# A two-layer encoder trunk on eight cores: another order of the first norms and projections, and another order of the transfers at each attention's end

## The chip, the cores and the metric

The kernel runs on all 8 cores of one Trainium2 chip. Each core computes one sequence of the batch; the cores exchange nothing. The metric is the device time of the slowest core in microseconds (us).

## The reference

The input is x (8, 2048, 1024) in float32. Sixteen meta tokens are put ahead of each sequence, so a core works on 2064 tokens of 1024 channels. Two layers follow, cut here to what matters:

```
h = rms_norm(x, norm1_g)
q, k, v, u, gate_pre = split(h @ w_in, [512, 1024, 1536, 2048])
g_pool, g_sb = split(sigmoid(gate_pre + b_gate), 2)
a = pool_mixer(u)            # trailing means over 2/4/8/16 tokens, 4 groups of 128 channels, a map per group
s = stick_breaking(q, k, v)  # 8 heads of 64, strictly causal, no softmax
merged = g_pool * (a @ w_branch_pool) + g_sb * (s @ w_branch_sb)
x = x + merged @ w_out
gt, up = split(rms_norm(x, norm2_g) @ w_ffn_in, 2)
x = x + (silu(gt) * up) @ w_ffn_out      # 2816 wide
```

The attention weight of key s for query t is beta_ts times the product of (1 - beta_tj) over the keys j between s and t, beta = sigmoid(q.k / 8). After the two layers there is a last rms_norm, and the meta tokens are dropped.

## The kernel before

**Tiles.** Channels lie on partitions, tokens on the free axis, in reversed order. Tile 0 is the 16 meta tokens, tiles 1 to 4 are 512 tokens each (tile 1 the earliest). They are worked through as 1, 2, 3, 0, 4 in layer 0 (ORDER) and 1, 2, 3, 4 in layer 1. Key and query blocks `kb` are 16 tokens (kb 0) and then 128 tokens each (kb 1 to 16).

**Engines.** Each engine has a program of its own, written out by hand; waits are on counters (mm_done, act_done, dve_done, pool_done) and on one counter for each kind of DMA. So an instruction that waits holds everything behind it on that engine. DMAs are issued by SyncE (queue q1, `SPq`) and by GpSimd (queue q0, `POOLq`). All casts from float32 to bf16 in a DMA are issued by GpSimd.

**Start of layer 0.** SyncE issues the loads of the tiles of x in the order 1, 2, 3, 0, 4 (L1343; each 2 MB, the meta tokens 64 KB). GpSimd issues the constants (L1257, L1258), the four 512-column slabs of w_in for q, k, v and u (L1177), pool_mix (L1173) and the cast of w_out from DRAM to DRAM (L1198). `first_norm(i)`: ScalarE squares eight 128-row pieces of a tile (L792) into two buffers by turns, TensorE sums each with a matrix of -1 (L417), ScalarE makes the inverse root (Ln L774, Exp L779) and VectorE scales x into h (L1003). `proj_fm` (L429) makes q or k of one tile in four groups m of 8 matmuls with 512 columns; `proj_tok` (L441) makes v or u of one block of 128 tokens in 8 matmuls of 512 columns. ScalarE moves the results out of PSUM (L800 q, L807 k, L813 v). TensorE's order is: norms 1, 2; q of tile 1; norm 3; q of tile 2; norms 0, 4; q of tiles 3 and 0; k of tiles 0 and 1; v of blocks 0 to 4.

**Attention.** It is worked through in units (kb, pair of heads), 68 in layer 0 and 64 in layer 1, by rising kb. TensorE makes the scores (`att_z`, L495, and the mask L502), ScalarE the sigmoid (L855) into one of three buffers in X, VectorE a running product (L1049) for each head `hh`, GpSimd the difference of neighbours as bf16 weights (L1230), SyncE issues a DMA transpose of them into FB (L1368), and TensorE multiplies with v (`att_av`, L522) three units later (LAG = 3), accumulating in PSUM bank 4. The remaining projections, the pool mixer and the gate and branch products of finished tiles are put between these steps by a plan. VectorE first clears the weight buffers (L1025 in X, L1026 in FB), as the transposes read past what is written. x itself is overwritten by the attention's buffers and is loaded again at the end (L1408; layer 0 from the input, layer 1 from `x_spill`). The merged branches of tiles 0 to 3 are kept in DRAM (`merged`).

**End of the attention.** In SyncE's loop over the units, after each transpose, `late` numbers the steps of the last three units. Before, it reads:

```
if late == 1:
    load_out_part(l, 0)
    load_out_part(l, 1)
elif late in (2, 3):
    load_out_part(l, late)
elif late == 4:
...
    merged_back(l, 1)
```

Here late == 1 is behind the second transpose of the last unit but two and late == 4 behind the first transpose of the last unit; left out are waits for the last scores (they read K, where the load goes) and for the last stores to `merged`. Each `load_out_part` (L1329) is 512 KB of w_out in bf16; `merged_back(l, i)` (L1336) loads the merged branches of tile i, 1 MB. Behind the loop come, in this order, x of tile 1, merged of tile 2, x of tile 2, merged 3, x 3, and so on. TensorE then runs `out_proj(l, 1)` (L647) with the last unit's `att_av` ahead of its fifth group (n == 4), `last_branch(l)` (L629: 8 groups of 4 matmuls, s @ w_branch_sb for tile 4), and `out_proj` of the other tiles. The groups of last_branch take PSUM banks that VectorE frees when it has added `out_proj(l, 1)` to x of tile 1 (L1083). The weights of last_branch come by a DMA of GpSimd that casts w_branch_sb from float32 (L1280, 2 MB read, 1 MB written), issued when the last transposes have landed. VectorE multiplies by the gate (L1074), GpSimd adds the halves (L1241). Then comes the feed-forward part (L665, L695).

Of the kernel before, what the change touches and what calls it, by code (L numbers as in the profile page):

```python
# [41 lines left out]
WBS0 = 8192  # L42
# [168 lines left out]
def build_once(tables, strict):  # L211
# [16 lines left out]
    woutb_d = dt("w_out_bf16", [DEPTH, D, D], BF16, kind="Internal").ap()  # L228
    mg_d = dt("merged", [128, 8, NT], BF16, kind="Internal").ap()

    with contextlib.ExitStack() as st:
# [28 lines left out]
        cast_done = [signal("cast_done%d" % c) for c in range(5)]  # L260
# [122 lines left out]
        def _(e):  # L383
# [28 lines left out]
            def first_norm(i):  # L412
                N = TT[i][1] - TT[i][0]
                b = next_bank(('sum', 'n0', i))
                for kc in range(8):
                    pe.wait_ge(act_done, ('sq', 'n0', i, kc))
                    e.matmul(PS(b, 0, N), lhsT=NEGONES, rhs=BW[:, (kc % 2) * 512:(kc % 2) * 512 + N],  # L417
                             start=kc == 0, stop=kc == 7).then_inc(*mm_done.event(('sum', 'n0', i, kc)))
                freed_by[b] = (act_done, ('ln', 'n0', i))
# [214 lines left out]
            def out_proj(l, i):  # L634
# [5 lines left out]
                for n in range(8):  # L640
                    if i == 1 and n == 4:
# [77 lines left out]
            for l in range(DEPTH):  # L719
# [3 lines left out]
                for m in range(4):  # L723
                    proj_fm(l, 1, m, 'q')
                if l == 0:
                    first_norm(3)
                else:
                    norm_sums(l - 1, 4, ('n2', l - 1))
                for m in range(4):
                    proj_fm(l, 2, m, 'q')  # L730
                if l == 0:
                    first_norm(0)
                    first_norm(4)
                for i in (3, 0):
                    for m in range(4 if i in PLANS[l].tiles else 0):
                        proj_fm(l, i, m, 'q')
                for i in range(2):
                    for m in range(4):
                        proj_fm(l, i, m, 'k')
                for kb in range(5):  # L740
                    proj_tok(l, kb, 'v')
# [12 lines left out]
        def _(e):  # L754
# [29 lines left out]
            def first_norm(i):  # L784
                t0, t1 = TT[i]
                act.wait_ge(x_in[i], 'x')
                for kc in range(8):
                    if kc >= 2:
                        act.wait_ge(mm_done, ('sum', 'n0', i, kc - 2))
                    elif PREV[i] is not None:  # L790
                        act.wait_ge(mm_done, ('sum', 'n0', PREV[i], kc + 6))
                    e.activation(out=BW[:, (kc % 2) * 512:(kc % 2) * 512 + t1 - t0], in_=X(kc, i),  # L792
                                 func=AF.Square).then_inc(*act_done.event(('sq', 'n0', i, kc)))
                rstd(i, 'n0', ('sum', 'n0', i, 7), ('h1', 0, PREV[i], 7) if PREV[i] is not None else None)
# [165 lines left out]
            for l in range(DEPTH):  # L960
                if l == 0:
                    first_norm(1)
                    first_norm(2)
                for m in range(4):
                    proj_q(l, 1, m)
                if l == 0:
                    first_norm(3)
                else:
                    norm_2(l - 1, 4)
                for m in range(4):  # L970
                    proj_q(l, 2, m)
                if l == 0:
                    first_norm(0)
                    first_norm(4)
                for i in (3, 0):
                    for m in range(4 if i in PLANS[l].tiles else 0):
                        proj_q(l, i, m)
                for i in range(2):
                    for m in range(4):
                        proj_k(l, i, m)  # L980
                for kb in range(5):
                    proj_v(l, kb)
# [516 lines left out]
```

## Time and profile before

| | |
|---|---|
| median of 3 runs | 2185.84 us (2185.34 to 2275.28) |
| the profiled execution's own time | 2189.42 us |
| its span, slowest core (core 3) | 2187.5 us |
| spans of the 8 cores | 2163.2 to 2187.5 us |
| PE busy | 1965.2 us, 90% |
| DVE, ACT, POOL busy | 56%, 36%, 30% |
| DMA | 222.86 MB, mean 102 GB/s |

The profile shows one execution on the slowest core. Engines: PE is TensorE's matmuls, PEld its weight loads, DVE VectorE, ACT ScalarE, POOL GpSimd, SP SyncE. The busy shares are means over stages that differ: at the start the loads of x set the pace, in the attention several engines by turns, in the feed-forward part TensorE alone. PEclk is the granted clock of TensorE, 1.0 for 2.4 GHz.

### The profile page before, as it was taken

How to read it: one execution, taken by the hardware profiler on the slowest of the kernel's cores; microseconds unless marked ns; L12 is line 12 of the kernel's file. 1: busy time of each engine (PE TensorE's matmuls, PEld its weight loads, DVE VectorE, ACT ScalarE, POOL GpSimd, SP SyncE). 2: the span in 40 equal slices, each digit the busy share in tenths (PEclk: the TensorE clock that was granted, in tenths of full speed). 3: DMA queues.
4: the chain of work that ended last, by engine and by line, in shares of the span. 5: the costliest groups of instructions: out<-in, count | busy, mean ns of one | idle time of the engine just before them, and what ended most of it. 6: DMA issues, size and time to landing. Idle time of an engine off the chain costs nothing.

```text
span 2187.5 us, 34455 instructions; the slowest of 8 cores (2163.2 to 2187.5 us)
## 1 busy us (share of the span) xinstructions
PE 1965.2 (90%) x12360; PEld 892.9 (41%) x12360; DVE 1234.8 (56%) x1241; ACT 778.6 (36%) x1285; POOL 649.4 (30%) x413
## 2 busy tenths in 40 slices
PE   4779898899489999999999898999848999999997
PEld 1334443344244444444444444444323444444443
DVE  2347577798456433434463676999835644343355
ACT  3346664555122111111254566655503211111134
POOL 1046466677320000000001664877732000000000
PEclk9889998999699999999999999999969999999999
DMA  9436487898990835713126555888789133033013
GB/s 205 78 60 101 74 152 126 133 169 149 211 203 9 116 46 72 96 27 52 39 78 116 94 91 109 182 176 158 146 174 210 31 59 50 9 58 44 15 39 116
DMA packets 413844, 222.86 MB, mean 102 GB/s; under 512 B 328496, under 2 KB 381872, under 8 KB 413360
## 3 DMA queue, kind: packets, MB, share of 16 engines
q1 hardware_dynamic: 369312, 151.31, 32.9%
q0 software_dynamic: 44368, 69.36, 22.5%
q8 instruction: 104, 1.70, 0.3%
q14 instruction: 60, 0.49, 0.1%
HBM read 187.15 MB, written 33.59 MB: 101 GB/s over the span
## 4 chain that ended last, share of the span: by engine, by line
PE 80%; DMA 5%; SPq 4%; issue 4%; ACT 3%; DVE 3%; POOL 0%; DVEq 0%; ACTq 0%; POOLq 0%
PE psb L665 26%; PE psb L695 14%; PE psb L441 5%; PE psb L538 5%; PE psb L559 5%; PE psb L429 5%; PE psb L647 4%; PE psb L522 4%; PE psb L495 3%; SPq L1368 3%; PE psb L545 3%; DMA X<-xT 2%; PE psb L568 2%; SPq L1343 1%; PE psb L407 1%
## 5 line engine op out<-in xcount | busy, mean ns | idle before, releaser
L1049 DVE TENSOR_TENSOR_SCAN X<-X,psb 128x656 f32<-128x656 f32 (+16 forms) x264 | 617.5, 2372 | 117.1 <-ACT X L855 116.7
L665 PE MATMUL psb<-H,MIX 128*128 128x512 bf16 x2816 | 617.9, 379 | 0.0
L1230 POOL TENSOR_TENSOR X<-X 128x272 bf16<-128x272 f32 (+16 forms) x198 | 389.4, 1970 | 333.3 <-DVE X L1049 283.5
L665 PEld LDWEIGHTS psb<-H,MIX 128*128 128x128 bf16 x2816 | 274.7, 98 | 330.3 <-issue 0.2
L1097 DVE TENSOR_TENSOR MIX<-FB,psb 128x512 bf16<-128x512 f32 x176 | 120.8, 687 | 427.4 <-PE psb L665 426.3
L924 ACT ACTIVATE FB<-psb 128x512 f32<-128x512 f32 (+2 forms) x182 | 106.2, 585 | 706.4 <-PE psb L665 682.3
L695 PE MATMUL psb<-MIX 128*128 128x512 bf16 (+1 forms) x1584 | 318.7, 357 | 9.7 <-DVE MIX L1097 9.5
L855 ACT ACTIVATE X<-psb 128x800 f32<-128x800 f32 (+10 forms) x356 | 288.6, 834 | 69.6 <-PE psb L495 46.2
L1119 DVE TENSOR_TENSOR X<-X,psb 128x512 f32<-128x512 f32 (+1 forms) x390 | 260.1, 680 | 61.2 <-PE psb L695 59.5
L1250 POOL DMA_DIRECT2D MIX<-w_ffn_in x24 | 21.5, 903 | 678.2 <-PE psb L695 574.6
L695 PEld LDWEIGHTS psb<-MIX 128*128 128x128 bf16 x1584 | 142.7, 98 | 178.1 <-issue 13.8
L522 PE MATMUL psb<-FB,MIX 128*64 128x128 bf16 (+2 forms) x2440 | 112.8, 230 | 62.6 <-DMA FB<-FB 36.5
L1003 DVE SCALAR_TENSOR_TENSOR H<-X,PRM,FB 128x512 bf16<-128x512 f32 (+1 forms) x152 | 90.4, 664 | 106.3 <-ACT FB L779 97.7
L1230 POOL TENSOR_TENSOR FB<-X 128x144 bf16<-128x144 f32 (+16 forms) x66 | 130.0, 1970 | 36.7 <-DVE X L1049 20.5
L538 PE MATMUL psb<-H,WB 128*128 128x512 bf16 x512 | 127.1, 393 | 13.3 <-ACT MIX L906 4.9
L647 PE MATMUL psb<-MIX,WB 128*128 128x512 bf16 (+1 forms) x576 | 118.4, 365 | 17.9 <-DMA MIX<-merged 17.9
L522 PEld LDWEIGHTS psb<-FB,MIX 128*64 128x64 bf16 (+1 forms) x2440 | 82.7, 112 | 120.5 <-issue 108.2
L559 PE MATMUL psb<-H,WB 128*128 128x512 bf16 x512 | 123.9, 386 | 0.0
L495 PE MATMUL psb<-MIX 64*128 64x400 bf16 (+10 forms) x712 | 112.8, 342 | 6.6 <-ACT X L855 5.8
L766 ACT ACTIVATE FB<-X 128x512 bf16<-128x512 f32 (+1 forms) x144 | 77.3, 577 | 56.5 <-DVE X L1119 39.9
L1083 DVE TENSOR_TENSOR X<-X,psb 128x512 f32<-128x512 f32 (+1 forms) x72 | 42.0, 625 | 92.5 <-PE psb L647 51.5
L843 ACT CAST MIX<-psb 128x128 bf16<-128x128 f32 (+1 forms) x132 | 34.8, 264 | 153.6 <-PE psb L522 151.7
(118 smaller groups left out, 1494.9 us busy)
## 6 DMA issues: line engine op xcount, KB each, us to landing
MIX<-w_ffn_in POOLq DMA_DIRECT2D x20, 1024.0 KB, 14.8
X<-xT SPq DMA_DIRECT2D x8, 2048.0 KB, 24.4
WB<-w_gates POOLq DMA_DIRECT2D x16, 768.0 KB, 7.9
WB<-w_gates_bf SPq DMA_DIRECT2D x16, 768.0 KB, 6.5
MIX<-w_ffn_out POOLq DMA_DIRECT2D x10, 1024.0 KB, 21.0
x_spill<-X SPq DMA_DIRECT2D x4, 2048.0 KB, 8.2
X<-x_spill SPq DMA_DIRECT2D x4, 2048.0 KB, 22.7
MIX<-merged SPq DMA_DIRECT2D x6, 1024.0 KB, 22.0
```

Source lines behind the costliest of these rows:

```text
L495: ins = e.matmul(PS(2 * r + hh, 0, k1 - k0, 0, nq), lhsT=mixv(Q0, hp, q0, q1, p0, p0 + 64), rhs=mixv(K0, hp, q0 + k0, q0 + k1, p0, p0 + 64 ...
L522: ins = e.matmul(PS(4, 0, nq, 64 * hh, 64 * hh + 64), lhsT=V(kk, h * 64, h * 64 + 64, nk), rhs=wt(u, hh, kb + 1, nq)[0:nk, n, :], start=n ...
L538: ins = e.matmul(PS(5, 0, N), lhsT=WB[:, o_:o_ + 128], rhs=H(kc, t0, t1), start=kc == 0, stop=kc == 7)
L559: ins = e.matmul(PS(5, 0, N), lhsT=WB[:, o_:o_ + 128], rhs=H(kc, t0, t1), start=kc == 0, stop=kc == 7)
L647: ins = e.matmul(PS(b, 0, t1 - t0), lhsT=WB[:, o_:o_ + 128], rhs=MG(kc, i), start=kc == 0, stop=kc == 7)
L665: ins = e.matmul(PS(b[gu], 0, N), lhsT=MIX[:, o_:o_ + 128], rhs=H(kc, t0, t1), start=kc == 0, stop=kc == 7)
L695: ins = e.matmul(PS(b, c, c + N), lhsT=MIX[:, o_:o_ + 128], rhs=MIX[:, ab + fc * 512:ab + fc * 512 + N], start=fc == 0, stop=fc == nfc - 1)
L855: e.activation(out=stick(l, u, nq)[:, :, 1 + k0:1 + k1], in_=z, func=AF.Sigmoid, scale=-1.0).then_inc(*act_done.event(('keep', l, s)))
L1049: e.tensor_tensor_scan(out=left, data0=left, data1=PS(7, 0, 1, 0, nq).to_broadcast([nq, n]), initial=1.0, op0=ALU.mult, op1=ALU.add).then_ ...
L1097: e.tensor_tensor(out=MIX[:, ab + fc * 512:ab + fc * 512 + N], in0=FW[:, lo:lo + N], in1=PS(home['fi', l, j, i, fc, 1], 0, N), op=ALU.mult ...
L1119: e.tensor_tensor(out=x, in0=x, in1=d, op=ALU.add).then_inc(*dve_done.event(('x2', l, j, i, n)))
L1230: e.tensor_tensor(out=weights(u, hh, nq)[:, 0:n], in0=stick(l, u, nq)[:, hh, 0:n], in1=stick(l, u, nq)[:, hh, 1:n + 1], op=ALU.subtract).t ...
```

## The change

**Start of layer 0.** The squares go into eight buffers (`squared`), so that they no longer wait for the sums. TensorE's order becomes: norms 1, 2; q and k of tile 1; norm 3; q of tile 2; norm 0; q of tile 3; v of blocks 1, 2; norm 4; v of blocks 3, 4; q and k of tile 0; v of block 0. ScalarE's squares of a tile stand further ahead (those of 3 between q and k of tile 1, those of 4 ahead of the moves of q of tile 3). GpSimd issues the u slab, pool_mix and the cast of w_out only when x of tile 4 has landed.

**Clearing.** VectorE clears less of X, and FB's part earlier; GpSimd clears 2176 float32 columns of X before its attention.

**Branch weights.** `cast_branch` casts w_branch_sb to bf16 in DRAM (1 MB written) behind `cast_out`, at the start for layer 0 and in layer 0's feed-forward part for layer 1. At the end of the attention SyncE loads it (1 MB), and GpSimd's casting load is gone.

**Order at the end of the attention.** SyncE loads merged of tile 1 at `late` 1, the four parts of w_out at `late` 2 and 3 (two each), the branch weights at `late` 4. The last unit's `att_av` stands ahead of the eighth group of `out_proj(l, 1)`.

```diff
-WBS0 = 8192
+WBS0 = 8704
...
-                    if i == 1 and n == 4:
+                    if i == 1 and n == 7:
                         att_av(l, len(PLANS[l].units) - 1)
...
-                for m in range(4):
-                    proj_fm(l, 1, m, 'q')
-                if l == 0:
+                    for kind in ('q', 'k'):
+                        for m in range(4):
+                            proj_fm(l, 1, m, kind)
                     first_norm(3)
+                    for m in range(4):
+                        proj_fm(l, 2, m, 'q')
+                    first_norm(0)
+                    for m in range(4):
+                        proj_fm(l, 3, m, 'q')
+                    for kb in (1, 2):
+                        proj_tok(l, kb, 'v')
+                    first_norm(4)
+                    for kb in (3, 4):
+                        proj_tok(l, kb, 'v')
+                    for kind in ('q', 'k'):
+                        for m in range(4):
+                            proj_fm(l, 0, m, kind)
+                    proj_tok(l, 0, 'v')
...
-            def first_norm(i):
+            def first_squares(i):
                 t0, t1 = TT[i]
                 act.wait_ge(x_in[i], 'x')
+                if PREV[i] is not None:
+                    act.wait_ge(mm_done, ('sum', 'n0', PREV[i]))
                 for kc in range(8):
...
+                    e.activation(out=squared(('n0',), i, kc), in_=X(kc, i),
...
-                e.memset(Xt[:, W0:W0 + 3 * W_N // 2], 0.0)
-                e.memset(FB[:, 2 * WT_N:2 * WT_N + W_N], 0.0)
+                e.memset(Xt[:, W0 + W_N:W0 + 3 * W_N // 2], 0.0)
...
+            def cast_branch(l):
+                e.dma_start(out=wbsb_d[l].rearrange("k (a c) -> (k a) c", c=512),
+                            in_=wbs_d[l].rearrange("k (a c) -> (k a) c", c=512)
+                            ).then_inc(*cast_done[5].event(('sb', l), 16))
...
+                pool.wait_ge(dve_done, ('h1', l, 4, 7))
...
+                e.memset(Xt[:, W0:W0 + W_N], 0.0).then_inc(*pool_done.event(('blank', l)))
...
+                if l == 0:
+                    pool.wait_ge(x_in[4], 'x')
                 load_in_slab(l, 1536, WB[:, 4096:8192], 2, 'u')
                 load_pmx(l)
                 if l == 0:
                     cast_out(0)
+                    cast_branch(0)
...
-                e.dma_start(out=FB[:, WBS0:WBS0 + 4096].rearrange("p (c n) -> p c n", n=1024),
-                            in_=wbs_d[l].rearrange("(c p) n -> p c n", p=128)).then_inc(*wbs_in.event(l, 16))
...
                         cast_out(l + 1)
+                        cast_branch(l + 1)
...
                         if late == 1:
-                            load_out_part(l, 0)
-                            load_out_part(l, 1)
-                        elif late in (2, 3):
-                            load_out_part(l, late)
-                        elif late == 4:
                             sp.wait_ge(mm_done, ('z', l, len(PLANS[l].steps) - 1))
                             for q in range(3):
                                 sp.wait_ge(mg_out[q], (l, kept[q::3][-1]))
                             merged_back(l, 1)
+                        elif late in (2, 3):
+                            load_out_part(l, 2 * late - 4)
+                            load_out_part(l, 2 * late - 3)
+                        elif late == 4:
+                            sp.wait_ge(cast_done[5], ('sb', l))
+                            sp.wait_ge(w_turned[len(units) % 2][1], (l, len(units) - 2, 1))
+                            e.dma_start(out=FB[:, WBS0:WBS0 + 4096].rearrange("p (c n) -> p c n", n=1024),
+                                        in_=wbsb_d[l].rearrange("(c p) n -> p c n", p=128)
+                                        ).then_inc(*wbs_in.event(l, 16))
```

## Rows read from the trace of the kernel before

**Rows 1.** A stretch: us, busy us of PE, PEld, DVE, ACT, POOL, PEclk, DMA share, GB/s

```profile
106.00:160.00 54.00, 37.76 (x286) 16.62 (x279) 26.37 (x40) 23.07 (x51) 22.19 (x37) 0.81 0.32 51
```

**Rows 2.** Start of layer 0, timeline: start us, us, engine, operation, idle before

```profile
37.79 9.06 PE L429 MATMUL psb<-H,WB 128*128 128x512 bf16 x32
...
72.45 1.15 ACT L792 ACTIVATE FB<-X 128x512 bf16<-128x512 f32 x2 [7.55 <-DMA X<-xT]
...
80.21 5.39 DVE L1003 SCALAR_TENSOR_TENSOR H<-X,PRM,FB 128x512 bf16<-128x512 f32 x8 [13.94 <-ACT FB L779]
...
86.42 2.78 DVE L1025 MEMSET X<- 128x3264 f32 x1 [0.82 <-DVE H L1003]
...
88.32 7.88 PE L429 MATMUL psb<-H,MIX 128*128 128x16 bf16 x64
...
96.13 8.91 PE L441 MATMUL psb<-MIX,H 128*16 128x512 bf16 x40
...
107.43 0.27 ACT L855 ACTIVATE X<-psb 16x32 f32<-16x32 f32 x2
```

**Rows 3.** DMAs issued at 5.3 to 6 us: KB each, us to landing

```profile
MIX<-w_in POOLq DMA_DIRECT2D x1, 1024.0 KB, 47.0
```

**Rows 4.** DMAs issued at 6.9 to 7.2 us, the same columns

```profile
w_out_bf<-w_out POOLq DMA_DIRECT2D x1, 2048.0 KB, 78.8
```

**Rows 5.** DMAs issued at 27 to 30 us, the same columns

```profile
X<-xT SPq DMA_DIRECT2D x1, 2048.0 KB, 44.9
```

**Rows 6.** DMA queues, 20 to 28 us: packets, MB, share of 16 engines

```profile
q1 hardware_dynamic: 654, 1.34, 54.6%
q0 software_dynamic: 654, 0.65, 53.2%
```

**Rows 7.** DMA queues, 64 to 72.4 us

```profile
q1 hardware_dynamic: 86, 0.16, 8.8%
```

**Rows 8.** DMA queues, 746 to 764 us, where only casts in DRAM run

```profile
q0 software_dynamic: 79, 2.06, 103.5%
```

**Rows 9.** DMA, 108 to 128 us: queue, then transposes with us to landing

```profile
q1 hardware_dynamic: 2112, 0.43, 10.6%
...
FB<-X SPq DMA_TRANSPOSE x10, 2.3
```

**Rows 10.** End of layer 0's attention, timeline

```profile
557.08 1.23 SPq L1329 DMA_DIRECT2D WB<-w_out_bf  x2
...
570.67 2.16 PE L522 MATMUL psb<-FB,MIX 128*64 128x128 bf16 x34 [9.25 <-DMA FB<-FB]
...
573.29 0.63 SPq L1336 DMA_DIRECT2D MIX<-merged  x1
...
580.64 0.56 SPq L1408 DMA_DIRECT2D X<-xT  x1
...
581.02 8.78 PE L647 MATMUL psb<-MIX,WB 128*128 128x512 bf16 x32 [8.18 <-DMA MIX<-merged]
...
592.83 4.28 DVE L1083 TENSOR_TENSOR X<-X,psb 128x512 f32<-128x512 f32 x7 [24.93 <-PE psb L647]
...
600.51 8.75 PE L629 MATMUL psb<-MIX,FB 128*128 128x512 bf16 x32 [2.51 <-DMA FB<-w_branch_sb]
...
609.10 13.98 PE L647 MATMUL psb<-MIX,WB 128*128 128x512 bf16 x64
```

**Rows 11.** End of layer 1's attention, timeline

```profile
1621.43 0.55 SPq L1408 DMA_DIRECT2D X<-x_spill  x1
...
1644.71 4.87 DVE L1083 TENSOR_TENSOR X<-X,psb 128x512 f32<-128x512 f32 x8 [40.92 <-DMA X<-x_spill]
...
1648.44 9.25 PE L629 MATMUL psb<-MIX,FB 128*128 128x512 bf16 x32 [9.54 <-DVE X L1083]
```

**Rows 12.** DMA, 1624 to 1632 us: queue, then one DMA

```profile
q1 hardware_dynamic: 611, 1.25, 84.8%
...
FB<-w_branch_sb POOLq DMA_DIRECT2D x1, 1024.0 KB, 24.0
```

More of the change, by code:

```diff
@@ L416, in first_norm @@
                     pe.wait_ge(act_done, ('sq', 'n0', i, kc))
-                    e.matmul(PS(b, 0, N), lhsT=NEGONES, rhs=BW[:, (kc % 2) * 512:(kc % 2) * 512 + N],
-                             start=kc == 0, stop=kc == 7).then_inc(*mm_done.event(('sum', 'n0', i, kc)))
+                    ins = e.matmul(PS(b, 0, N), lhsT=NEGONES, rhs=squared(('n0',), i, kc), start=kc == 0, stop=kc == 7)
+                ins.then_inc(*mm_done.event(('sum', 'n0', i)))
                 freed_by[b] = (act_done, ('ln', 'n0', i))
@@ L782, in _, with first_rstd @@
             home = tables['home']
[L784 removed]
+            def first_squares(i):
                 t0, t1 = TT[i]
                 act.wait_ge(x_in[i], 'x')
+                if PREV[i] is not None:
+                    act.wait_ge(mm_done, ('sum', 'n0', PREV[i]))
                 for kc in range(8):
[L788 to L792, printed above, removed]
+                    e.activation(out=squared(('n0',), i, kc), in_=X(kc, i),
                                  func=AF.Square).then_inc(*act_done.event(('sq', 'n0', i, kc)))
[L794 removed]
+            def first_rstd(i):
+                rstd(i, 'n0', ('sum', 'n0', i), ('h1', 0, PREV[i], 7) if PREV[i] is not None else None)
             def proj_q(l, i, m):
@@ L961, in _ @@
                 if l == 0:
[L962 to L967, printed above, removed]
-                else:
+                    for i in (1, 2):
+                        first_squares(i)
+                        first_rstd(i)
+                    for m in range(4):
+                        proj_q(l, 1, m)
+                    first_squares(3)
+                    for m in range(4):
+                        proj_k(l, 1, m)
+                    first_rstd(3)
+                    for m in range(4):
+                        proj_q(l, 2, m)
+                    first_squares(0)
+                    first_rstd(0)
+                    first_squares(4)
+                    for m in range(4):
+                        proj_q(l, 3, m)
+                    for kb in (1, 2):
+                        proj_v(l, kb)
+                    first_rstd(4)
+                    for kb in (3, 4):
+                        proj_v(l, kb)
+                    for m in range(4):
+                        proj_q(l, 0, m)
+                    for m in range(4):
+                        proj_k(l, 0, m)
+                    proj_v(l, 0)
+                else:
+                    for m in range(4):
+                        proj_q(l, 1, m)
                     norm_2(l - 1, 4)
[L970 to L982, printed above, removed]
+                    for i in (2, 3):
+                        for m in range(4):
+                            proj_q(l, i, m)
+                    for i in range(2):
+                        for m in range(4):
+                            proj_k(l, i, m)
+                    for kb in range(5):
+                        proj_v(l, kb)
                 attention(l)
@@ L1214, in attention @@
             def attention(l):
+                pool.wait_ge(dve_done, ('h1', l, 4, 7))
+                if l > 0:
+                    for i in PLANS[l].tiles:
+                        pool.wait_ge(x_spilled[i], l)
+                e.memset(Xt[:, W0:W0 + W_N], 0.0).then_inc(*pool_done.event(('blank', l)))
+                pool.wait_ge(pool_done, ('blank', l))
                 pool.wait_ge(dve_done, ('blank', l))
```

37 lines of the change are left out of this document (17 added, 20 removed).

## The prediction, made before the changed kernel ran

> **What bounds the kernel now.** I read the table of spans and busy shares first: TensorE is busy 90% of 2187.5 us, so what can be won is its 220 us of idle time, and what can be lost is more of it. Then the timeline of TensorE and ScalarE through the two stretches that the change touches, to see which wait ends last there, and the DMA view of the same stretches, to see what the transfers wait for.
>
> Start of layer 0: after 62 us ScalarE stands 7.55 us until x of tile 4 lands, and TensorE's projections of tile 3 come behind it; the reader is to see that the squares start at 72.45, and that everything from k on (88.32) and v (96.13) to the first sigmoid (107.43) runs in one piece behind that landing [rows 2]. TensorE has work that does not need tile 4 (k of tile 1, v of blocks 1 to 4, tile 3), queued behind the norm that does.
>
> The attention's beginning is bound by latency, not by TensorE: busy 37.76 of 54 us, clock 0.81, DMA share 0.32 [rows 1].
>
> End of layer 0's attention: TensorE multiplies the last but one unit at 570.67, stands 8.18 us for merged of tile 1, and later 2.51 us for the branch weights; last_branch starts at 600.51, out_proj of tile 2 at 609.10 [rows 10]. End of layer 1's: x of tile 1 is issued at 1621.43 and lands at about 1644.6; last_branch starts at 1648.44 [rows 11]. The row names VectorE as what ended that wait, but the first addition was over at 1645.4, and the branch weights, issued within the stretch that begins at 1624, took 24.0 us, to 1648 [rows 12]: they came last.
>
> **The start, TensorE's order.** A group of 8 matmuls with 512 columns costs 1.78 us (8.91 us for 40), so four groups cost 7.1; q of tile 1 costs 9.06 at the cold clock; q and k of tile 0 cost 7.88 - 7.1 = 0.8 each [rows 2]. I start at 37.79, as before (norms 1 and 2 keep their place; that the squares no longer alternate with the sums gives under 1 us, left out). q1 to 46.9; k1 to 54.0 (its weights are issued ahead of v's, which land at 4.6 + 47.0 = 51.6 [rows 3], and need to be there at 46.9: the slab of v took as long again as one slab more in the queue, some 10 us, so k's at about 41.6); norm 3's sums 1.8, their squares being done beside k1: 55.8; q2 62.9; norm 0, where ScalarE squares only behind q2's last move, 2.3: 65.2; q3 72.3; v1, v2 75.9; norm 4's sums 77.7; v3, v4 81.2; q0, k0 82.8; v0 84.5. Beside it h of tile 4: sums end at 77.7, some 1.7 us for Ln and Exp (0.6 us each and the handovers, an estimate), 8 x 0.75 us on VectorE (5.39 us from the first to the last but one, rounded up): 85.4. VectorE then clears a third of 3264 columns, 0.9 us of 2.78, and ScalarE loads a table, 1.3 us: first sigmoid at 87.6 instead of 107.43, 20 us earlier [rows 2].
>
> **Does tile 4 land in time?** ScalarE asks for it at about 65. Before, it lands at 27.45 + 44.9 = 72.4 [rows 5]. Both queues then hold work, and they take turns: 654 packets each in 8 us [rows 6]. In the changed order GpSimd's queue is empty from 51.6 on. Half of the remaining 20.8 us goes away: 62. Bounds: 6.3 us (1024 packets at both queues' 164 per us) behind 51.6 gives 58; no help at all gives 72.4, which costs 7 us of the 20. I take 62, as the equal counts are measured in this very stretch, and charge nothing.
>
> **What this pushes back.** Behind the landing GpSimd issues u (1 MB, 6.3 us at 164 packets per us, from 64), pool_mix (1 us) and the casts of w_out and w_branch_sb, 2.1 + 1.05 MB. Casts from DRAM to DRAM go at 2.06 MB in 18 us, in packets of 26 KB on average [rows 8]: 27 us, from 71 to 98. The first transposes come 0.9 us behind the first sigmoid, at 88.5. So for 9.5 us the attention's latency chain shares the DMA engines with these packets. What that does to small packets is seen on the tail of tile 4, when the w_out cast had begun (it landed at 7.0 + 78.8 = 85.8 [rows 4]): 86 packets of q1 in 8.4 us, 5.4 on each engine, 1.6 us each, against 0.10 us in free running [rows 7]. A transpose there has 2112 / 14 = 151 packets, 9.4 on each engine, and lands in 2.3 us without neighbours [rows 9]; beside casts it would take up to 15 us. The first ones, of 16 columns, are smaller than that mean. Loss between 0 and 9.5 us; I take 6, near the upper end, because the tail of tile 4 is the nearest row. Start: 20 - 6 = 14 us.
>
> The Trainium skill ("DMA: Bandwidth & Descriptors", Queues, rings and completion order) says that each DMA engine takes turns between its queues and changes only when a whole packet is through. Taken strictly it lets one transpose packet through for each cast packet of several us; the sum would then lose all of the 9.5 us instead of 6.
>
> **What is costed at nothing.** GpSimd's clearing of 2176 columns: 1.9 us at VectorE's pace (2.78 x 2176 / 3264), twice that as the other bound, from 85.4 to 87.3 or 89.2; GpSimd's first subtraction would be due at 88.3, so at most 1 us. VectorE's clearing of FB lies in its wait for tile 4 (13.94 us idle before the row [rows 2]); without that cover it costs its 1.9 us. u and the gate slabs are needed over 100 us later. Layer 1's start: the same clears lie beside TensorE's projections. cast_branch for layer 1 is one more DMA issue and 1.05 MB / 0.114 = 9 us of DMA in the feed-forward part, between slabs of weights that are used some 85 us apart. If that cover is gone, 9 us.
>
> **End of layer 0.** merged 1 is issued at 557.1, where two parts of w_out stood, instead of 573.29; both are 1 MB, so the transpose behind it is not moved. The next transpose has 1 MB of w_out ahead instead of 0.5: I add 2 us (0.5 MB at 0.17 to 0.3 MB/us is 2 to 3), so the last but one unit is multiplied at 572.7, and out_proj of tile 1 starts at 574.8 rather than 581.02. Three groups more stand ahead of the last unit: 8.8 (cold) + 5.3 + 1.3 + 1.8 = 592.0, by when that transpose is long there. last_branch now needs a bank that VectorE frees with x of tile 1: landed at 592.8 before, 12.2 us after its issue at 580.64 [rows 10]. Its issue moves back by 2 (the branch weights are now ahead of it on SyncE's queue, and the transposes are later), but q0 no longer competes: from 582.6, 6.3 to 12.2 us, so 589 to 595. I take 592: last_branch at 592.5, warm and in 7.1 us, out_proj of tile 2 at 599.6 instead of 609.10: 9 us.
>
> **End of layer 1.** x of tile 1 is issued some 3 us later, at 1624.4. Its rate before GpSimd's load began to matter was 611 packets in 8 us [rows 12], which is 13.4 us for 1024; with 2 us for what is ahead: 1640; last_branch at 1641 instead of 1648.4: 7 us. Bounds: it lands 3 us later than before, 1647.6 (gain 0), or at 6.3 us for the load, 1633 (gain 15). I take the measured rate of this very transfer. What is late next is then x of tile 1 in both layers.
>
> **Sum.** 14 + 9 + 7 = 30 us off the profiled execution's own 2189.42 (span 2187.5 and 1.9 around it), 2159.4. The median is 3.6 us below that execution, so I predict 2185.8 - 30 = 2156.
>
> **Rivals.**
> A. The casts do not disturb: the transposes of the first units are so small that they slip between. Start 20, ends 16: 2150; with the upper bounds of both ends, 11 and 15, 2140. For it: DMA share 0.32 there [rows 1]. Against: the tail of tile 4.
> B. x of tile 1 is bound by memory, not by the other queue. It then lands 2 to 3 us later than before in both layers (594.8 and 1647.6), out_proj of tile 2 starts 6 us and 1 us earlier; the order of merged 1 buys nothing. 14 + 7: 2165; with the whole collision, 10 + 2, 2174. For it: layer 1's load runs at 76 packets per us while it has the engines nearly alone. Against: in layer 0 a load of the same size took 12.2 us beside the branch load, which is what taking turns gives.
> C. Strict turns between packets: transposes stop until 98. 10.5 + 16: 2159. The page named above is its rule; its price here is from rows 2 and 8.
> D. Slower. The casts of w_out and w_branch_sb run at well under 0.114 MB/us when eight cores do it at once beside transposes, and the attention's chain stands until they are through. It decides against the change when 3.1 MB take longer than 53 us (to 124, so that the loss is more than 20 + 16): under 0.058 MB/us. At 0.045: 69 us, to 140, loss 51.5, net 15.5 slower: 2201. For it: w_out was under way from some time behind 51.6 to 85.8, which proves only 0.061. Against: rows 8.
> That the order itself does nothing is excluded by the timeline: TensorE's 16 us without tile 4 are there to be filled.
>
> **How the numbers follow.** Forecast 0.48, A 0.2, B 0.2, C 0.08, D 0.04. Range 2140 to 2174: it takes in the bounds of A, B and C and leaves out D and the tails. Within 2% (43.7 us, about what a measurement of this kernel tells from no change) lie the forecast, B, C and half or more of A; faster than 2142.1 needs nearly all upper bounds together, 0.1; slower by over 2% is the far part of D, 0.02.
>
> **What would show it.** The first sigmoid at 86 to 90; tile 4's landing at 58 to 65; w_out and w_branch_sb casts over at about 98; landing times of the first transposes well above 2.3 us until then; TensorE's order without a wait over 3 us from 37 to 84. At the ends: no wait on merged; last_branch waiting on VectorE's additions to tile 1, in layer 1 by some 9 us; the last unit's multiplication behind seven groups without a wait. Wrong would make it: tile 4 landing at 72; a sum above 53 us for the casts; a transpose at the attention's end that lands more than 4 us later than now, since two parts of w_out and then the branch weights stand ahead of the last ones; or GpSimd's clearing on the path.

## The result, and the profile after

The changed kernel takes 2169.6 us where the kernel before, in the same session, takes 2185.6 (means of three and of two runs); runs in which the cores of one die show a lower granted clock are left out, here and below. The ratio is 0.9927 [0.9898, 0.9956]: 16 us faster, with an interval from 10 to 22. That is less than 2%, but the interval does not reach no change. I had forecast 30 us. The time lies in the range, but only about half of the forecast gain came.

The profiled execution took 2168.89 us, span 2167.0 on core 4. TensorE is still the busiest engine:

```profile
span 2167.0 us, 34430 instructions; the slowest of 8 cores (2148.8 to 2167.0 us)
...
PE 1954.7 (90%) x12360; PEld 891.6 (41%) x12360; DVE 1230.6 (57%) x1241; ACT 775.5 (36%) x1285; POOL 652.9 (30%) x415
```

**The start.** First the timeline of the start of layer 0 on core 4, which answers to [rows 2] (columns: start, us, engine, line, operation, idle time before and what ended it):

```profile
62.05 0.88 POOL L1209 DMA_DIRECT2D WB<-w_in  x1 [56.60 <-DMA X<-xT]
62.80 4.25 ACT L802 ACTIVATE FB<-X 128x512 bf16<-128x512 f32 x8
...
63.66 0.55 POOL L1230 DMA_DIRECT2D w_out_bf<-w_out  x1
...
77.71 5.39 DVE L1032 SCALAR_TENSOR_TENSOR H<-X,PRM,FB 128x512 bf16<-128x512 f32 x8 [11.19 <-ACT FB L791]
...
83.22 1.91 POOL L1256 MEMSET X<- 128x2176 f32 x1 [18.50 <-DVE H L1032]
...
85.88 0.27 ACT L867 ACTIVATE X<-psb 16x32 f32<-16x32 f32 x2
...
86.78 1.20 SPq L1408 DMA_TRANSPOSE FB<-X  x1
...
89.40 16.76 SPq L1408 DMA_TRANSPOSE FB<-X  x3
102.10 0.20 POOL L1273 TENSOR_TENSOR X<-X 16x16 bf16<-16x16 f32 x1 [14.89 <-DMA FB<-X]
...
104.72 0.22 PE L523 MATMUL psb<-FB,MIX 16*64 16x16 bf16 x2 [17.36 <-DMA FB<-FB]
```

GpSimd's wait for tile 4 ends at 62.05 and ScalarE squares without a wait at 62.80, where before it stood until 72.45 [rows 2]. The first sigmoid (L867) starts at 85.88 instead of 107.43 (that is core 3; the means of the cores stand below). But the order's gain is partly given back at once. The first transposes, issued from 86.78 on, take 14 to 16.5 us to land, against 2.3 [rows 9]. SyncE stands 16.76 us in issuing three of them, GpSimd waits 14.89 us for one to read its buffer, and TensorE waits 17.36 us for its first weights. The DMA view of 82 to 90 us on the same core, and two lines of that of 90 to 98, say who has the engines:

```profile
q0 software_dynamic: 32, 1.05, 122.9%
...
FB<-X SPq DMA_TRANSPOSE x2, 15.3
FB<-FB SPq DMA_TRANSPOSE x1, 16.5
```

```profile
q0 software_dynamic: 40, 0.82, 83.1%
q1 hardware_dynamic: 20, 0.00, 0.4%
```

In the first 8 us 32 packets of GpSimd's queue moved 1.05 MB: 32 KB each, and not one packet of SyncE's queue got through, though transposes are due only from 86.78 on. In the next 8 us it was 20 packets. The cast of w_out landed at 99, that of w_branch_sb at 104.4. The stretch from the first sigmoid on, beside [rows 1], is emptier and at a lower granted clock, 0.65 against 0.81 (0.63 on core 3, the core of [rows 1]):

```profile
86.00:140.00 54.00, 26.89 (x192) 11.74 (x194) 16.91 (x32) 14.59 (x35) 15.03 (x30) 0.65 0.42 65
```

**The end of layer 0's attention**, core 3, the core of [rows 10]:

```profile
543.31 2.52 SPq L1408 DMA_TRANSPOSE FB<-X  x1
546.09 0.63 SPq L1376 DMA_DIRECT2D MIX<-merged  x1
547.66 5.75 SPq L1408 DMA_TRANSPOSE FB<-X  x1
...
553.51 1.14 SPq L1369 DMA_DIRECT2D WB<-w_out_bf  x2
...
560.26 1.18 SPq L1369 DMA_DIRECT2D WB<-w_out_bf  x2
561.59 5.37 SPq L1408 DMA_TRANSPOSE FB<-X  x1
562.44 2.16 PE L523 MATMUL psb<-FB,MIX 128*64 128x128 bf16 x34 [11.89 <-DMA FB<-FB]
564.53 13.21 PE L648 MATMUL psb<-MIX,WB 128*128 128x512 bf16 x56
567.12 1.28 SPq L1422 DMA_DIRECT2D FB<-w_branch_sb_bf  x1
568.50 5.44 SPq L1408 DMA_TRANSPOSE FB<-X  x1
573.99 0.57 SPq L1452 DMA_DIRECT2D X<-xT  x1
...
577.67 1.25 PE L523 MATMUL psb<-FB,MIX 128*64 128x128 bf16 x34
...
584.77 4.87 DVE L1111 TENSOR_TENSOR X<-X,psb 128x512 f32<-128x512 f32 x8 [27.99 <-DMA X<-xT]
585.61 9.41 PE L630 MATMUL psb<-MIX,FB 128*128 128x512 bf16 x32 [4.29 <-DVE X L1111]
594.85 13.98 PE L648 MATMUL psb<-MIX,WB 128*128 128x512 bf16 x64
```

Counted from the transpose that stands ahead of all that was reordered (554.43 before, 543.31 now), x of tile 1 is issued at 30.7 us instead of 26.2 and lands at 41.4 instead of 38.3; last_branch starts at 42.3 instead of 46.1; out_proj of tile 2 at 51.5 instead of 54.7. The wait for merged is gone, its place is taken by one of 4.29 us for VectorE's additions to tile 1. last_branch is 0.7 us longer than before (9.41 against 8.75), not 1.7 shorter. Its first 4 us run at half the clock, PEclk 0.50 (columns as in [rows 1]):

```profile
585.60:589.60 4.00, 3.99 (x10) 1.44 (x11) 4.00 (x8) 4.00 (x7) 0.00 (x0) 0.50 0.89 227
```

**The end of layer 1** on the same core has the same shape, beside [rows 11]:

```profile
1609.79 0.59 SPq L1452 DMA_DIRECT2D X<-x_spill  x1
...
1622.46 4.87 DVE L1111 TENSOR_TENSOR X<-X,psb 128x512 f32<-128x512 f32 x8 [35.27 <-DMA X<-x_spill]
...
1623.29 9.39 PE L630 MATMUL psb<-MIX,FB 128*128 128x512 bf16 x32 [7.61 <-DVE X L1111]
```

**Means over the eight cores.** A single core misleads here, so from each kernel's profiled execution I took the same events on all cores and averaged. "First sigmoid" is counted here from the load of its table, 1.3 us ahead of the row shown above. "Behind it" is the time from there to the last sigmoid of layer 0; "end 0" and "end 1" run from a layer's last sigmoid to the first weight load of out_proj of tile 2.

| mean of 8 cores, us | first sigmoid | behind it | end 0 | end 1 | span |
|---|---|---|---|---|---|
| before | 106.1 | 444.1 | 56.6 | 60.4 | 2174.3 |
| after | 82.5 | 456.9 | 53.3 | 59.1 | 2158.3 |

The start gained 23.6 and lost 12.8 behind the first sigmoid, the ends gained 3.3 and 1.3: 15.4 of the 16.0 us. The feed-forward part and layer 1's attention hardly moved (579.5 and 578.8; 397.4 and 397.2).

### The profile page after: what moved, and what is told of

It reads as the page before. It is cut to its first block, busy times and chain, and to the rows that moved or that the text cites. A ratio compares the mean times of both kernels' runs of the same rounds, so it can differ in the third digit from the quotient of the medians.

```text
span 2167.0 us, 34430 instructions; the slowest of 8 cores (2148.8 to 2167.0 us)
## 1 busy us (share of the span) xinstructions
PE 1954.7 (90%) x12360; PEld 891.6 (41%) x12360; DVE 1230.6 (57%) x1241; ACT 775.5 (36%) x1285; POOL 652.9 (30%) x415
## 4 chain that ended last, share of the span: by engine, by line
PE 80%; DMA 5%; issue 4%; SPq 4%; DVE 3%; ACT 3%; POOL 0%; DVEq 0%; ACTq 0%; POOLq 0%
PE psb L666 27%; PE psb L696 14%; PE psb L430 5%; PE psb L442 5%; PE psb L560 5%; PE psb L539 5%; PE psb L648 4%; SPq L1408 4%; PE psb L523 3%; PE psb L496 3%; PE psb L546 3%; PE psb L569 2%; DMA X<-xT 2%; PE psb L408 1%; DVE X L1077 1%
## 5 line engine op out<-in xcount | busy, mean ns | idle before, releaser
L867 ACT ACTIVATE X<-psb 128x800 f32<-128x800 f32 (+10 forms) x356 | 288.5, 834 | 68.5 <-PE psb L496 45.0
L539 PE MATMUL psb<-H,WB 128*128 128x512 bf16 x512 | 125.3, 389 | 15.9 <-ACT MIX L918 5.1
```

Of the source, the lines that this page charges most:

```text
L539: ins = e.matmul(PS(5, 0, N), lhsT=WB[:, o_:o_ + 128], rhs=H(kc, t0, t1), start=kc == 0, stop=kc == 7)
L867: e.activation(out=stick(l, u, nq)[:, :, 1 + k0:1 + k1], in_=z, func=AF.Sigmoid, scale=-1.0).then_inc(*act_done.event(('keep', l, s)))
```

## The experiments

Ratios are against the kernel before on the same chip, with their 95% intervals; microseconds beside them are (1 - ratio) x 2185. Edits are cut, and against the changed kernel where nothing else is said.

**1. The start alone** (`start_only`): the changed kernel with the old ends, GpSimd's casting load, and so only the cast of w_out at the start.

```diff
                     cast_out(0)
-                    cast_branch(0)
...
+                        if late == 1:
+                            load_out_part(l, 0)
+                            load_out_part(l, 1)
+                        elif late in (2, 3):
+                            load_out_part(l, late)
+                        elif late == 4:
```

> The change's start alone: the new order of norms and projections, u, pool_mix and the w_out cast behind tile 4, the clearing by GpSimd; the ends of the attention as before, with GpSimd's casting load. Theory (the casts in DRAM hold the first transposes nearly for as long as they run): only 2.1 MB of casts are left to collide, over 9 us earlier than with w_branch_sb behind them, so the attention's first sigmoid stays at 82 to 86 us and most of the 12.8 us that the changed kernel loses there is saved; 14 to 20 us faster than before, as much as or more than the whole change. Rival (the loss sits in something that the new order itself brings, GpSimd's clearing or the later u): 8 to 11 us faster, and the transposes land as late as in the changed kernel.

Measured: 0.9908 [0.9875, 0.9942], 20 us. That is not told apart from the 16 of the whole change, as the intervals overlap. The means say more: the first sigmoid is at 81.3, and 449.3 us lie behind it, a loss of 5.2 instead of 12.8. On core 3 the cast of w_out landed at 90.8, and the transposes issued at 86.36, 89.61 and 91.33 landed at 91.0, 92.4 and 93.6.

**2. The ends alone** (`ends_only`): the old order and clearing at the start, the new order at the ends, w_branch_sb cast in DRAM.

```diff
-                    for kind in ('q', 'k'):
-                        for m in range(4):
-                            proj_fm(l, 1, m, kind)
+                for m in range(4):
+                    proj_fm(l, 1, m, 'q')
```

> The change's ends alone, with cast_branch behind cast_out at the old start, where both are over before the first transpose. Theory (x of tile 1 bounds last_branch, and its issue moves back by 4 to 5 us since the last transposes have more ahead of them): 3 to 6 us faster, last_branch waits for VectorE's additions in both layers. Rival (the ends are worth the 16 us that were forecast, and the changed kernel shows less because of its start): 12 to 16 us faster.

Measured: 0.9964 [0.9943, 0.9985], 8 us. End 0 takes 50.2 us (6.4 less than before), end 1 55.4 (5.0 less), so half of the 16 I had forecast, or somewhat more; neither the theory (3 to 6) nor the rival (12 to 16) fits well. The parts alone come to 28 us, together they give 16. One seam is known: with both parts the second cast lies beside the first transposes, which costs 7.6 us (12.8 against 5.2). The other 4 are within what the intervals leave open.

**3. The casts moved behind unit 24** (`casts_late`), with the changed kernel's everything else:

```diff
+                    if l == 0 and u == 24:
+                        cast_out(0)
+                        cast_branch(0)
...
-                    cast_out(0)
-                    cast_branch(0)
+                    pass
```

> The changed kernel with both casts of layer 0 (w_out and w_branch_sb, 3.1 MB) issued behind unit 24 of the attention instead of at tile 4's landing. Theory: transposes at the attention's beginning land in 2.3 us again, first sigmoid unchanged, so 10 to 13 us are won there; where the casts now run the units are longer and the multiplication is three units behind, so less than half is given back: 5 to 12 us faster than the changed kernel, ratio to before 0.987 to 0.990. Rival (whatever stands first in the attention is slow, casts or not): same as the changed kernel, 0.9927.

Measured: 0.9976 [0.996, 0.9993], slower than the changed kernel. The first half of the theory holds: the first transposes land in 2.3 us (84.08 to 86.4 on core 3), and the 17th scan comes 15.9 us behind the first sigmoid in the mean of the cores, against 29.6 in the changed kernel and 15.7 before. But the loss is only moved, and is larger there: 469.9 us behind the first sigmoid, 25.8 more than before. The timeline of GpSimd on core 3:

```profile
157.60 0.55 POOL L1230 DMA_DIRECT2D w_out_bf<-w_out  x1
158.14 0.52 POOL L1235 DMA_DIRECT2D w_branch_sb_bf<-w_branch_sb  x1
159.39 1.49 POOL L1273 TENSOR_TENSOR X<-X 128x784 bf16<-128x784 f32 x1 [0.73 <-DVE X L1077]
188.74 2.94 POOL L1273 TENSOR_TENSOR X<-X 128x784 bf16<-128x784 f32 x2 [27.86 <-DMA FB<-X]
```

One wait of 27.86 us for a transpose, about what the casts need (they land 23.1 and 29.7 us behind their issue). That the casts hold the transposes up at both places where the two meet is thereby shown; moving them to this place in the attention buys nothing.

**4. The casts in small packets** (`cast_rows`): same bytes, same place, the access pattern runs over rows of 2 KB on the written side instead of whole blocks.

```diff
-                e.dma_start(out=woutb_d[l].rearrange("k (a c) -> (k a) c", c=512),
-                            in_=wout_d[l].rearrange("k (a c) -> (k a) c", c=512)
+                e.dma_start(out=woutb_d[l].rearrange("(k p) n -> p k n", p=128),
+                            in_=wout_d[l].rearrange("(k p) n -> p k n", p=128)
```

and the same for w_branch_sb.

> The changed kernel with the casts of w_out and w_branch_sb written with rows taken 128 apart, so that the DMA engines should get packets of 1 to 2 KB instead of 32 KB; same bytes, same place. Theory (what holds the transposes is the size of the cast's packets, as turns are taken by packet): transposes land in 3 to 6 us during the casts, 8 to 12 us faster than the changed kernel. Rival (it is the casts' bytes, or writing to DRAM, that slow the engines): the transposes land as late as before and the time stays within 2 us of the changed kernel's.

Measured: 0.9879 [0.9834, 0.9924], 26 us faster than before, 10 more than the changed kernel by the middle values; the two intervals overlap in part. The issue of the first transpose on core 3, and the DMA view of 82 to 90 us, to be read beside that of the changed kernel above:

```profile
83.92 1.18 SPq L1408 DMA_TRANSPOSE FB<-X  x1
```

```profile
q0 software_dynamic: 414, 0.84, 101.9%
...
FB<-X SPq DMA_TRANSPOSE x3, 8.9
FB<-FB SPq DMA_TRANSPOSE x1, 9.2
```

414 packets of 2 KB move 0.84 MB at about the same rate, the casts land at 94.8 and 100.2, and the first four transposes take 9 to 9.6 us instead of 14 to 17. That is more than the 3 to 6 us of the theory. 451.2 us lie behind the first sigmoid: the loss is 7.1 instead of 12.8. Taken whole, the size of the packets accounts for some 6 of the 13 us.

How it does so stays open. The Trainium skill ("DMA: Bandwidth & Descriptors", Queues, rings and completion order) says that a DMA engine changes from one queue to the next only when a whole packet is through. If the packets of the profile are what takes turns, this trace agrees only in part: beside the smaller packets the transposes do land sooner, but the transpose issued at 83.92 has not one packet through by 90, while 309 packets of the cast, 0.3 us each on one of 16 engines, start from 84 on. On the eight cores the first packet of the first transpose starts 4.6 to 5.9 us behind its issue here, 6.2 to 8.0 in the changed kernel, and 1.2 without casts. So most of the wait for the first packet does not depend on the size; the gain comes behind it.

**5. The casts ahead of u and pool_mix** (`rows_first`, on top of `cast_rows`), so that they begin sooner:

```diff
+                    cast_out(0)
+                    cast_branch(0)
                 load_in_slab(l, 1536, WB[:, 4096:8192], 2, 'u')
                 load_pmx(l)
-                    cast_out(0)
-                    cast_branch(0)
```

> cast_rows with the two casts issued ahead of the u slab and pool_mix, which nobody needs for another 100 us. Theory (the casts' place in time decides how much of them meets the transposes): the casts end near 92 us instead of 100, the loss at the attention's beginning falls from 6.4 us to 0 to 3, u's small packets share the engines with the first transposes instead; 3 to 5 us faster than cast_rows, ratio 0.985 to 0.988. Rival (u's 1 MB takes the casts' place and costs the same): no change against cast_rows.

Measured: 0.9885 [0.9862, 0.9909], 451.1 us behind the first sigmoid: no change. What is due on that queue is 4.2 MB in either order. With u last the first transpose on core 3 lands 9.2 us behind its issue, at 94.6, ahead of u (99.1): u's small packets beside it hold it as long as the cast's 2 KB packets did (8.9 us).

**6. x of tile 1 ahead of half of w_out** (`rows_x1_early`, on top of `cast_rows`): SyncE issues merged 1, w_out 0 and 1, x of tile 1, w_out 2 and 3, the last transpose, then the branch weights.

```diff
-                            load_out_part(l, 2 * late - 4)
-                            load_out_part(l, 2 * late - 3)
+                            if late == 3:
+                                load_x(1)
+                            else:
+                                load_out_part(l, 0)
+                                load_out_part(l, 1)
                         elif late == 4:
+                            load_out_part(l, 2)
+                            load_out_part(l, 3)
+                        elif late == 5:
...
```

> cast_rows with SyncE's order at the attention's end by due time: merged of tile 1, w_out parts 0 and 1, x of tile 1, w_out parts 2 and 3, the last transpose, then the branch weights. Theory (last_branch waits for x of tile 1, and that only because of its place in SyncE's queue): no wait on VectorE's additions ahead of last_branch; the last unit's multiplication waits 1 to 3 us for its transpose instead; out_proj of tile 2 starts 2 to 4 us earlier in layer 0 and 3 to 8 in layer 1, counted from the last sigmoid; ratio 0.983 to 0.987. Rival (the engines are full from the last unit but two on, and every order ends at the same time): the same wait under another name, within 1 us of cast_rows per layer.

Measured: 0.9871 [0.985, 0.9892], the fastest ratio of all, but not told apart from `cast_rows`. VectorE's additions no longer stand ahead of last_branch, which runs in 7.07 us in layer 1, yet TensorE now waits for w_out (2.62 us in layer 1 on core 3) and the last unit's multiplication is over later (41.4 and 44.0 us behind the last sigmoid, against 37.8 and 38.2): ends 50.9 and 53.1, against 51.2 and 55.6. The 2 to 4 us of the theory for layer 0 did not come, 2.5 of the 3 to 8 for layer 1 did. Most of what one transfer gains in the order another loses.

**7. A quarter of the branch weights** (`rows_quarter_branch`, one run, against `cast_rows`); this kernel leaves out three quarters of the weights and is there for its time alone:

```diff
-                            e.dma_start(out=FB[:, WBS0:WBS0 + 4096].rearrange("p (c n) -> p c n", n=1024),
-                                        in_=wbsb_d[l].rearrange("(c p) n -> p c n", p=128)
+                            e.dma_start(out=FB[:, WBS0:WBS0 + 1024],
+                                        in_=wbsb_d[l, 0:128, :]
```

> cast_rows, but the branch weights' load at the attention's end brings only the first 128 of 512 rows (256 KB instead of 1 MB), and last_branch multiplies all four groups with these; the rest of the weights is left out. Theory (bytes on SyncE's queue ahead of x of tile 1 move its landing one for one): x of tile 1 is issued and lands 2 to 3 us earlier after the last sigmoid than in cast_rows, last_branch starts 2 to 3 us earlier in each layer. Rival (x is bound by memory): issued earlier, lands when it did.

Measured: 2149.91 us once; ends 48.4 and 52.0, that is 2.8 and 3.6 us less than in `cast_rows`. 0.75 MB less on the path is worth 3 us. By the means x of tile 1 is issued 2.5 and 2.8 us earlier and lands 2.2 and 2.7 earlier, so the rival, x bound by memory whenever it is issued, is out. In layer 1 on core 3, VectorE starts its additions to x of tile 1 at 1604.23, and TensorE's wait ahead of last_branch is 2.58 us:

```profile
1604.23 4.87 DVE L1111 TENSOR_TENSOR X<-X,psb 128x512 f32<-128x512 f32 x8 [27.00 <-DMA X<-x_spill]
...
1605.07 8.75 PE L630 MATMUL psb<-MIX,FB 128*128 128x512 bf16 x32 [2.58 <-DVE X L1111]
```

With experiment 6 this says that the ends are paid for in bytes on SyncE's queue, more than by their order.

**8. The last multiplication back ahead of the fifth group** (`rows_av4`, one run, otherwise `cast_rows`):

```diff
-                    if i == 1 and n == 7:
+                    if i == 1 and n == 4:
```

> cast_rows with the last unit's multiplication ahead of the fifth group of out_proj of tile 1 again instead of the eighth. Theory: its transpose lands 20 to 21 us behind the last but one's, four groups last 9 us, so TensorE waits 3 to 5 us for it there; but last_branch waits for x of tile 1 behind it anyway, so out_proj of tile 2 starts at most 1 us later. Rival (the move to the eighth group is what the ends gain): 3 to 5 us later in each layer.

Measured: 2155.86 us once; ends 51.2 and 54.7, no loss against `cast_rows`. Last_branch behind it waits for x of tile 1 in either order, and that comes no sooner.

**9. The casts beside the load of tile 4** (`rows_free_x1`, on top of `rows_x1_early`): GpSimd issues them right behind v, without the wait for tile 4, so that they are over when the attention begins.

```diff
-                    pool.wait_ge(x_in[4], 'x')
-                load_in_slab(l, 1536, WB[:, 4096:8192], 2, 'u')
-                load_pmx(l)
-                if l == 0:
                     cast_out(0)
                     cast_branch(0)
+                load_in_slab(l, 1536, WB[:, 4096:8192], 2, 'u')
+                load_pmx(l)
```

> rows_x1_early with the two casts (small packets) issued right behind the v slab, without waiting for tile 4. Theory (the casts' 27 us of the DMA engines cannot be hidden, only placed): tile 4 shares the engines with them and lands near 70 us instead of 60, the first sigmoid comes 4 to 8 us later than the 82 us of the others, but the casts are over before the first transpose and the 6 to 7 us of loss behind it are gone; within 3 us of rows_x1_early. Rival (a transpose is far more sensitive to a cast beside it than the load of tile 4): 4 to 7 us faster than rows_x1_early, ratio 0.984 or below.

Measured: 0.9949 [0.993, 0.9968], 17 us slower than `rows_x1_early`. Both sizes that I had put down missed. 443.6 us lie behind the first sigmoid, so the loss there is all gone, but tile 4 lands at 89.7 on core 3, far later than before the change (72.4), and the first sigmoid is at 104.4 in the mean:

```profile
89.76 4.26 ACT L802 ACTIVATE FB<-X 128x512 bf16<-128x512 f32 x8 [25.47 <-DMA X<-xT]
...
106.42 0.27 ACT L867 ACTIVATE X<-psb 16x32 f32<-16x32 f32 x2
```

From 60 to 68 us both queues moved about 320 packets of 2 KB each, an even share; the load of tile 4 has to share the engines until its last byte, with 3.1 MB beside it instead of none.

**10. The late casts in small packets** (`rows_late`, one run): experiment 3 with the access patterns of experiment 4.

```diff
-                e.dma_start(out=woutb_d[l].rearrange("k (a c) -> (k a) c", c=512),
+                e.dma_start(out=woutb_d[l].rearrange("(k p) n -> p k n", p=128),
```

> casts_late with the small packets of cast_rows: both casts of layer 0 issued behind unit 24. In casts_late 16 scans there took 25.7 us longer than in the kernel before. Theory (the size of the cast's packets decides how far a transpose gets beside it): 8 to 15 us longer. Rival (transposes of 5 and more blocks have so many packets that turns cost the same with packets of either size): 20 us or more.

Measured: 2174.3 us once; 464.7 us behind the first sigmoid, a loss of 20.6 instead of 25.8. Small packets help here by 5 us, about as much as at the start, but most of the cost stays: the 8 to 15 us of the theory missed, and the rival's 20 or more held.

| mean of 8 cores, us | first sigmoid | behind it | end 0 | end 1 | span |
|---|---|---|---|---|---|
| start_only | 81.3 | 449.3 | 55.1 | 57.6 | 2149.7 |
| ends_only | 105.0 | 445.3 | 50.2 | 55.4 | 2162.7 |
| casts_late | 82.1 | 469.9 | 50.7 | 56.9 | 2166.7 |
| cast_rows | 81.5 | 451.2 | 51.2 | 55.6 | 2145.7 |
| rows_x1_early | 82.5 | 451.5 | 50.9 | 53.1 | 2146.9 |
| rows_free_x1 | 104.4 | 443.6 | 50.4 | 54.3 | 2159.7 |
| rows_late | 81.8 | 464.7 | 51.4 | 54.6 | 2159.1 |

The table also shows how firm one execution is. The ends of `start_only` have the code of before and take 1.5 and 2.8 us less; the ends of the changed kernel, `casts_late` and `cast_rows` have one code and differ by 2.6 and 3.5 us. Terms of 3 us are at the edge of what such means tell; the ratios of the timed runs carry the verdicts, and they too overlap where kernels differ by 10 us or less.

## Why the prediction was wrong

**TensorE's order and tile 4: right, the gain put 3.6 us too low.** Forecast: tile 4 at 62, first sigmoid at 87.6, 20 us earlier. Measured on core 4: 62.0 and 85.88; mean of the cores 23.6 us earlier. Halving the remaining time of the load because GpSimd's queue falls empty [rows 5, 6] was the right arithmetic.

**The casts beside the first transposes: right in kind, the term was mis-sized.** I took 6 us, between 0 and 9.5; the loss was 12.8, above the upper bound. Two of its numbers failed. The casts ended at 104, not 98, since u and pool_mix took until 79 on the way, not until 71; so the bound itself was too low. And within the time that they overlap almost nothing slips between: with 32 KB packets the first transposes landed only when the second cast was nearly through, which is close to rival C's picture. The granted clock stood at 0.63 in this stretch on core 3, against 0.81 before [rows 1]; what that adds is within the 12.8 and was not in my sum. Net of the start: 10.8 instead of 14.

**The ends: this is the step that failed**, 4.6 us by the means instead of 16, and 11.4 at best, in `ends_only`. The order did what it says: merged is waited for nowhere, out_proj of tile 1 starts about 6 us earlier in both layers (24.5 and 24.9 us behind the last sigmoid, 30.4 and 30.9 before). What becomes late next, x of tile 1, was named rightly too. But:

- *"Its issue moves back by 2", and by 3 in layer 1.* It moved back by 4.5 and 5 us on core 3, since each of the last transposes now has 1 MB ahead of it on its queue and SyncE issues x behind them all. Nor did it land 3 us sooner after its issue in layer 0: it took 10.7 us, 9.4 forecast, 12.1 before. It landed 3.1 us later than before, where the forecast had it 0.7 earlier. That is rival B's landing, at 3 us instead of 2.
- *"last_branch ... warm and in 7.1 us".* It took 9.2 to the next group of matmuls, as TensorE had stood 4.29 us ahead of it and then ran its first 4 us at a granted clock of 0.50. These 2.1 us, with 4.2 for the late start, are the whole of layer 0's difference on core 3: 9.5 - 6.3 = 3.2, and 3.1 was measured. `rows_x1_early`, where no wait stands there, shows the 7.07 us.
- *Layer 1's 7 us were read from one core.* What I read [rows 11, 12] is of core 3, on which that end took 70.1 us; the eight cores lay between 54.1 and 70.1, with a mean of 60.4. On core 3 the gain was 8.4 us, near the forecast; on the mean of the cores it was 1.3. Without GpSimd's casting load beside it the load of x did become shorter, from 18.6 to 12.5 us in the mean (from 23.2 to 12.2 on core 3), but its issue went from 30.6 to 36 us behind the last sigmoid, and the two cancel to 0.6. Why the cores differ so was not tried.

**The other terms.** GpSimd's clearing took 1.91 us, at VectorE's pace as assumed, and is not on the path. cast_branch for layer 1 cost nothing that the means show. Of the rivals, A (the casts do not disturb) is excluded, D (casts so slow that they eat the gain) too, as they ran at 3.1 MB in 25 us. Of B the landing time of x of tile 1 in layer 0 came true, not its reason: in experiment 7 x lands earlier as soon as it is issued earlier. C held nearly for the first transposes. Their terms together, 10.5 for the start and 7 for the ends, would have given 17.5 us, near the 16 measured; I had put each as if the other did not happen. That closeness is in part luck: the start gained 23.6 where C has 20 and lost 12.8 where C has 9.5, and the two misses cancel.

What is settled: the loss behind the first sigmoid comes from the casts (experiments 3, 9, 10: it goes with them, and is 0 where they are over), and some 6 of its 13 us go when their packets are small (4), by one profiled execution of each kernel. Why the first packet of a transpose waits nearly as long beside small packets stays open. That the issue of x of tile 1, behind more bytes on SyncE's queue, sets the ends is shown by experiment 7 for `cast_rows`. What is only argued: that the changed kernel's ends are 2 to 4 us worse than those of `cast_rows` and `ends_only`, which have the same code, by chance; the cause of that difference stays open.

**The better version.** `cast_rows` (0.9879) and `rows_x1_early` (0.9871) beat the kernel before, and by the middle values the change too, by some 10 us; only the interval of `rows_x1_early` (up to 0.9892) lies clear of the changed kernel's (from 0.9898). The simpler is `cast_rows`, a change of two access patterns.

## What to carry to other kernels

A cast or copy in DRAM that "has nothing to do with" the work beside it should be priced as holding up every small transfer for nearly its whole length, and moved to where no transfer is waited for; if it must lie beside a latency chain, try an access pattern that makes small packets (here it took the loss from 12.8 to 7.1 us). When a load that is waited for is pulled forward in a full queue, add the bytes up in front of the next one that is waited for: the order alone gives only the difference. And read a wait that ends with a DMA on all cores before a term is priced from it.

## What was not expected of the hardware

- The casts from DRAM to DRAM ran in packets of 32 KB, 4.9 us each in the view of 82 to 90 us, and in packets of 2 KB, 0.3 us each, at about the same rate: 1.05 and 0.84 MB in 8 us.
- The same 3.1 MB in packets of 32 KB cost 12.8 us beside the first small transposes and 25.8 at unit 24 of the attention; in packets of 2 KB 7.1 beside the first transposes, 20.6 at unit 24 and some 22 beside the load of tile 4.
- Between the issue of a transpose on SyncE's queue and its first packet lie 1.2 us without a cast on the other queue, 4.6 to 5.9 beside a cast in packets of 2 KB and 6.2 to 8.0 beside one in packets of 32 KB.
- Loading the same 2 MB of x at the same place of layer 1 took between 13.4 and 23.6 us on the eight cores before, and between 10.9 and 14.9 after.
